# Combine stage of a trunk layer: two sets of eight row buffers, and the first diagonal weights made before the wait for the gate vectors

**Profiler page.** The page is one execution under the profiler, slowest core; times in us unless marked ns, Lnnn a source line. Parts: engine busy times, 40 slices in busy tenths (PEclk is TensorE's granted clock), DMA queues, the critical chain, the costliest instruction groups (busy, mean ns, idle before and its releaser), DMA issues. The chain is left out here.

```text
span 1951.4 us, 27224 instructions
## 1 busy us (share of the span) xinstructions
PE 1796.3 (92%) x9540; PEld 972.0 (50%) x9541; DVE 662.8 (34%) x1057; ACT 326.0 (17%) x599; POOL 561.6 (29%) x703
## 2 busy tenths in 40 slices
PE   6998998999799999998998499999999999999955
PEld 4444556997455655554454144444444444444422
DVE  4015512444875250001474222222222222222245
ACT  1003212222534110000121011111111111111100
POOL 0000002232112011110143444444444444444353
PEclk7999999999999999999988799999999999999978
DMA  9731103000101111514000799999899998999276
GB/s 380 277 140 38 54 27 129 7 4 18 41 28 41 44 53 54 197 65 151 35 22 1 276 396 396 395 397 400 322 342 403 399 395 322 344 401 371 86 284 244
DMA packets 110544, 389.17 MB, mean 199 GB/s; under 512 B 16487, under 2 KB 19143, under 8 KB 109946
## 3 DMA queue, kind: packets, MB, share of 16 engines
q1 hardware_dynamic: 79438, 292.29, 39.4%
q0 software_dynamic: 31024, 95.70, 13.1%
HBM read 342.95 MB, written 44.98 MB: 199 GB/s over the span
## 5 line engine op out<-in xcount | busy, mean ns | idle before, releaser
L2129 PE MATMUL ps_gu_b<-we_gu,merged 128*128 x1120 | 507.4, 596 | 13.1 <-DVE merged L2222 13.1
L2129 PEld LDWEIGHTS ps_gu_b<-we_gu,merged 128*128 128x128 f32 x1120 | 205.6, 191 | 253.7 <-issue 253.7
L2054 POOL DMA_INDIRECT merged<-h_dram,idx_b x288 | 277.8, 965 | 77.1 <-issue 66.9
L1257 PE MATMUL ps_merge<-hT_back,merge_ring 128*128 128x512 f32 (+1 forms) x1024 | 285.8, 435 | 14.3 <-ACT merge_gate L1348 11.0
L2113 PE MATMUL ps_y_b<-we_dn,proj 128*128 x560 | 251.8, 592 | 1.1 <-ACT proj L2163 1.1
L1257 PEld LDWEIGHTS ps_merge<-hT_back,merge_ring 128*128 128x128 f32 x1024 | 159.0, 191 | 141.1 <-issue 136.8
L2203 DVE TENSOR_TENSOR proj<-proj,ps_gu_b 128x256 f32<-128x256 f32 x70 | 29.5, 421 | 507.5 <-ACT proj L2154 507.5
L2113 PEld LDWEIGHTS ps_y_b<-we_dn,proj 128*128 128x128 f32 x560 | 106.3, 190 | 134.8 <-issue 134.8
L2067 POOL DMA_DIRECT2D y_dram<-proj x70 | 41.2, 588 | 322.9 <-ACT proj L2159 322.9
L617 PE MATMUL ps_in<-hT,w_tiles 128*128 128x128 f32 (+1 forms) x384 | 109.8, 447 | 6.2 <-PEq L110 6.2
L1225 POOL TENSOR_TENSOR merged<-merged,merge_part 128x640 f32<-128x640 f32 x23 | 37.7, 1641 | 227.3 <-DVE merge_part L1421 227.3
(11 more groups left out here) (381 smaller groups left out, 1977.2 us busy)
## 6 DMA issues: line engine op xcount, KB each, us to landing
we_gu<-we_gate SPq DMA_DIRECT2D x64, 1024.0 KB, 10.6
we_gu<-we_up SPq DMA_DIRECT2D x64, 1024.0 KB, 12.5
we_dn<-we_down SPq DMA_DIRECT2D x128, 512.0 KB, 5.6
y_dram<-proj POOLq DMA_DIRECT2D x70, 512.0 KB, 7.0
wmod<-w_mod SPq DMA_DIRECT2D x6, 4096.0 KB, 21.3
merge_ring<-w_merge SPq DMA_DIRECT2D x32, 640.0 KB, 3.8
w_tiles<-w_mix SPq DMA_DIRECT2D x22, 512.0 KB, 3.3
merged<-h_dram,idx_b POOLq DMA_INDIRECT x288, 6.2
```

The source lines that it names most:

```text
L1257: mm = pe.matmul(logit(b)[:, lo:hi], w[:, f % 2, k * P:(k + 1) * P], hT[:, k, lo:hi], start=(k == 0), stop=(k == KD - 1))
L2054: pool.indirect_dma_start(xg[:, b, g * D // Q:(g + 1) * D // Q], None, quarters, bass.IndirectOffsetOnAxis(ap=idx[:, b, g:g + 1], axis=0)) ...
L2129: mm = pe.matmul(ps_gu[:, b, :].rearrange("p (c n) -> p c n", c=2), xT[:, b, k, :], w_gu[:, bass.ds(slot, 1), k // 4, :, k % 4, :].rearran ...
```

**Old kernel.**

- time, median of 3 runs: 1955.28 us (1951.83 to 1957.52)
- profiled execution: time, span: 1953.06 us, 1951.4 us
- combine: first gather issued, last gather issued, last matmul ends: 1861.73, 1930.83, 1940.88 us
- last VectorE operation ends: 1947.85 us
- gather (L2274), 40 of them: mean time of GpSimd: 1126 ns, 941 ns median, 0.30 us between two of them
- gather, from issue to landing: 5.0 / 6.5 / 8.8 us (min, median, max)
- GpSimd's idle time at L2274 that ended with VectorE's L2314, with TensorE's L2288: 11.1 us (2 times), 4.8 us (5 times)
- one addition on VectorE (L2314): 1283 ns
- DMA, sixteen 5 us slices from 1861 to 1941, GB/s: 202 401 413 371 342 370 132 324 320 380 408 326 147 294 355 152
- their DMA busy share: 0.71 1.01 1.03 1.00 0.97 0.93 0.42 0.93 0.97 1.00 1.02 0.84 0.47 0.95 0.98 0.37

**Reference program.**

```python
# moe_ffn: idx, w are the 8 experts of a token and their weights
routed = routed_experts(t, idx, w, ...)      # sum over 8 of w * y[expert, token]
shared = swiglu(t, ws_gate, ws_up, ws_down)
...
x = x + (gate_f * moe_ffn(h, p))             # trunk_layer
...
y = rmsnorm(h, g_final)                      # 1024 columns, written out
```

**Change tried.**

`rows_g` gets two sets of eight buffers, and the semaphores of arrival two sets likewise; tile t uses set t % 2, and a gather of tile t waits for the use of tile t-2. VectorE's wait for the gate vectors and `g_final` moves behind the first two `diagonals`.

```diff
-    RING, ON_PE = TOP_K, 5
+    RING, ON_PE, LAPS = TOP_K, 5, 2
-        rows = a.sb("rows_g", [P, RING, D])
+        rows = a.sb("rows_g", [P, LAPS, RING, D])
-        got = a.ring("got", RING)
+        got = [a.ring(f"got{lap}", RING) for lap in range(LAPS)]
...
-                    if t >= 1 and j < ON_PE:
-                        pool.wait_ge(used, (t - 1) * ON_PE + j + 1)
-                    elif t >= 1:
-                        pool.wait_ge(added, (t - 1) * (TOP_K - ON_PE) + j - ON_PE + 1)
-                    pool.indirect_dma_start(rows[:, j, :], None, m.y_dram[0:T * TOP_K, :],
+                    if t >= LAPS and j < ON_PE:
+                        pool.wait_ge(used, (t - LAPS) * ON_PE + j + 1)
+                    elif t >= LAPS:
+                        pool.wait_ge(added, (t - LAPS) * (TOP_K - ON_PE) + j - ON_PE + 1)
+                    pool.indirect_dma_start(rows[:, t % LAPS, j, :], None, m.y_dram[0:T * TOP_K, :],
...
-                                            ).then_inc(got[j], 16)
+                                            ).then_inc(got[t % LAPS][j], 16)
...
-                        pe.wait_ge(got[j], 16 * (t + 1))
+                        pe.wait_ge(got[t % LAPS][j], 16 * (t // LAPS + 1))
...
-                dve.wait_ge(vec_in, 48)
...
                 diagonals(0)
                 diagonals(1)
+                dve.wait_ge(vec_in, 48)
                 for t in range(NT):
                     acc = m.acc[:, t, :]
                     for j in range(ON_PE, TOP_K):
-                        dve.wait_ge(got[j], 16 * (t + 1))
+                        dve.wait_ge(got[t % LAPS][j], 16 * (t // LAPS + 1))
```

More of the change, by code:

```diff
@@ L2284, in _ @@
                     for j in range(ON_PE):
-                        pe.wait_ge(got[j], 16 * (t + 1))
+                        pe.wait_ge(got[t % LAPS][j], 16 * (t // LAPS + 1))
                         for c in range(2):
                             cut = slice(c * 512, (c + 1) * 512)
-                            mm = pe.matmul(ps[:, t % 2, cut], diag[:, t % 2, j, :], rows[:, j, cut],
+                            mm = pe.matmul(ps[:, t % 2, cut], diag[:, t % 2, j, :], rows[:, t % LAPS, j, cut],
                                            start=(j == 0), stop=(j == ON_PE - 1))
@@ L2312, in _ @@
                     for j in range(ON_PE, TOP_K):
-                        dve.wait_ge(got[j], 16 * (t + 1))
-                        dve.scalar_tensor_tensor(out=acc, in0=rows[:, j, :], scalar=m.weight[:, t, j:j + 1],
+                        dve.wait_ge(got[t % LAPS][j], 16 * (t // LAPS + 1))
+                        dve.scalar_tensor_tensor(out=acc, in0=rows[:, t % LAPS, j, :], scalar=m.weight[:, t, j:j + 1],
                                                  in1=acc, op0=ALU.mult, op1=ALU.add).then_inc(added, 1)
```

**Predicted.** The gathers were taken to bound the end. Gains were 8 us at 362 GB/s, 15 us at 400, capped by VectorE at 12.4; without a stated sum it expected 9.5 us less, 1945.8 us, range 1941.5 to 1950.

**Effect.** Run time went down by 0.64%.

| | before | after |
|---|---|---|
| time, median of 6 runs each, measured together | 1954.85 us (1951.24 to 1959.39) | 1942.7 us (1940.62 to 1945.66) |
| ratio, 95% interval | | 0.9936 [0.9921, 0.9951] |
| span of the profiled execution | 1951.4 us | 1941.6 us |
| stage: issue of the first gather to end of the last VectorE operation | 1861.73 to 1947.85, 86.1 us | 1863.82 to 1937.98, 74.2 us |
| last row landed, after the first issue | 77.1 us | 62.1 us |

The landing of the last row is taken from TensorE's last wait for one: in the kernel after, that wait ended at about 1925.9 us. The kernel is 12.2 us faster, and the stage of the change accounts for 12.0 us in the two profiled executions.

What follows compares the result with a forecast made beforehand.

Steps and rivals of the forecast that it cites:

- The direction and the holes: Last 90 us: faster by over 0.3% (chance 0.84); the holes of 132 and 147 GB/s, 5.6 us of idle DMA, should close.
- A tile that was finished long ago: Gathers with two sets: each waits only for a tile finished long ago, instead of GpSimd waiting 6.03 us for VectorE's additions.
- The rate of the gathers: Sixteen slices, 24.7 MB: at 362 GB/s 68 us instead of 76, 8 us gained; at 400 GB/s 15 us.
- cap on the gain: VectorE at 11.5 us a tile ends at about 1935.5 instead of 1947.85, so 12.4 us gained at most.
- GpSimd's issue: Issue of the forty gathers on GpSimd: 40 x 1.43 = 57 us, ending near 1919 and landing in time.
- The earlier diagonals: Start of the stage: they give nothing, since the first row lands at 1870.4, when they are ready anyway.
- The strongest way to no gain: VectorE and DMA always busy: gathers issued and moved slower, 76 us again, about 1954 us; chance of within 0.3% was 0.14.

**Why the prediction was right, and where its size came out low.**

**The main cause.** With one set of eight row buffers a gather could be issued only once the same row of the tile before had been used, and the use by VectorE came after the tail of the tile before that. With a second set GpSimd issues all forty gathers one after another. The last row lands 62.1 us after the first issue instead of 77.1 us, and VectorE, which from the second tile on had waited 12.6 us for rows and for TensorE, never waits for them again. From there the end is VectorE's own work, four tiles of 10.7 to 11.5 us. With two sets alone the kernel took 1942.31 us against 1954.65 us before, with the earlier diagonals alone 1955.67 us; so the second set is the whole of the gain.

**The direction and the holes: right.** The prediction read two holes in the DMA stream, 132 and 147 GB/s, put them down to the buffer waits and said that they would close. After, every slice from 1871 to 1921 us moved 406 to 419 GB/s, and the idle time before every gather but the first is 0.30 or 0.31 us.

**"A tile that was finished long ago": too strong.** The prediction had a gather wait for such a tile once there were two sets. In the trace after, the gather at 1895.94 us went into a buffer that VectorE's addition had freed at 1894.79 us, and GpSimd was busy with the gather before until 1895.63 us. So the buffer had been free for only 0.8 us when GpSimd came to it. When VectorE was given 2.5 us of further work in each tile, one of the forty gathers did wait for an addition, 0.65 us.

**The rate of the gathers: the term that was mis-sized.** The prediction took 362 GB/s, the mean of the slices with a high busy share, as the rate that would hold after the change, and so forecast the last row 8 us earlier. The DMA engines moved 406 to 419 GB/s, and the last row landed 15 us earlier, counted from the first issue. The 362 GB/s was a rate under the old waits. By the median landing times, 40 gathers x 6.5 us in 77.1 us are 3.4 gathers in flight on average before, the holes included, and 40 x 9.1 in 62.1 us are 5.9 after; both are estimates. With both sets kept, but no more than four gathers allowed in flight, the mean rate was 323 GB/s, and the kernel took 1954.8 us, as much as the kernel before. Whether the number in flight or the gaps that the waits leave in GpSimd's issue lower the rate, no run here separates.

The Trainium skill, "DMA: Bandwidth & Descriptors", section "Measured (HBM→SBUF, 128 partitions, SWDGE, issued from GpSimd)", gives 425 GB/s for one transfer of 16 MB by a single core; the 406 to 419 GB/s of this trace, where a gather is 0.52 MB, come near to that. The same page of the Trainium skill, section "Anatomy of one DMA — SWDGE (gpsimd) path", has a fixed part of about 2 us for each transfer, mostly the wait for the confirmation of the last write. No run here shows that part by itself: the shortest landing of a gather, counted from its issue on GpSimd, was 4.9 us, with at most four in flight.

**What sets the end: VectorE, not the gathers.** The prediction gave VectorE's pace only as a cap on the gain, 12.4 us, and let the gathers set the end. The 9.5 us that it forecast lie between the 8 us by its rate and this cap, and none of its terms gives them. With the gathers faster than forecast, the cap is what came: 12.2 us measured, and 12.0 us in the profile. That the time fell inside the range, 1941.5 to 1950 us, is in part luck: without VectorE's cap the 15 us of the gathers would have made about 1940 us. The timelines of TensorE and VectorE after the change show who sets the end (start, us, engine, line, [idle before]):

```profile
1925.98 1.98 PE L2288 MATMUL ps_sum<-rows_g,diag_w 128*128 128x512 f32 x4 [0.51 <-DMA rows_g<-y_dram,y_row]
...
1931.12 1.22 DVE L2320 TENSOR_TENSOR branch<-branch,ps_sum 128x1024 f32<-128x1024 f32 x1
```

The last row lands at about 1925.9 us, which ends TensorE's wait. TensorE is done at 1927.96 us, and VectorE takes the sum at 1931.12 us, so the gathers had 3.2 us to spare. When VectorE was given two further additions in each tile, 2.5 us, the kernel took 1952.6 us, 9.9 us more than with the change alone. That is the work of four tiles, as a chain on VectorE pays it; had the gathers still set the end, only the last tile's 2.5 us would have come through.

**GpSimd's issue: right that it would not set the end, high in size.** It was put at 40 x 1.43 = 57 us; it took 53.5 us, from 1863.82 to 1917.33 us. It left little room all the same: from the first to the last issue 51.9 us passed, and from the first to the last landing 53.4 us. Whether a faster issue would have moved the rows faster, no run here shows.

**The earlier diagonals: right.** They were forecast to give nothing, since they are ready when the first row lands. Alone, they left the time at a ratio of 1.0002 [0.9985, 1.002]. In the kernel after, the diagonals are ready at 1864.7 us and the first row lands at 1872.6 us, and TensorE waits for the row, as before. With the second set alone TensorE's first matmul waited for the diagonals, 9.3 us after the first issue instead of 8.9, and the stage was no longer for it (74.1 us against 74.2).

**The strongest way to no gain: it did not come.** It was that gathers would be issued and moved slower once VectorE and the DMA engines were always busy. GpSimd's mean for a gather fell from 1126 to 1040 ns, and the rate rose.

**What to carry to other kernels.**

When waits for buffers are taken off a stream of transfers, do not take the mean of its old busy slices as the rate that it will reach. Take it from the slices that drew on transfers issued without such a wait (here the 401 and 413 GB/s at the start of the stage, with the first eight gathers, not 362). Then set two times side by side, that of the stream at this rate and that of the engine that consumes it, counted from the trace without the waits to be removed; here the longer one was the new time. The consumer's idle time for those waits (here 12.6 us on VectorE) is an estimate of the most that can be gained, and where the stream is faster, as here, also of what is gained (12.2 us).

**What the runs showed of the hardware.**

A busy share of the DMA engines near 1 does not tell their rate. In the kernel before, shares of 0.97 to 1.00 went with 320, 342, 371 and 380 GB/s, and shares of 1.01 to 1.03 with 401 to 413; in the kernel after, 1.02 to 1.04 went with 406 to 419 GB/s. So shares only 0.07 apart went with rates almost 100 GB/s apart.

Indirect gathers of 128 rows of 4 KB with at most four in flight ran at a mean of 323 GB/s, and a gather landed in 6.3 us (median). Without that limit the rate was 406 to 419 GB/s, and a gather landed in 9.1 us. The longer landing of a single gather was no loss to the stream.

TensorE's waits for rows went together with a lower clock. In the kernel before, after idle stretches of 5.52 and 2.27 us, the granted clock was 0.50 from 1911 to 1913 us, and four matmuls took 3.27 us; at a clock of 1.00 four took 1.98 us.
